# Moving the last upward slot's weight split ahead of the turn's activation and upward sum

## The chip, the cores and the metric

The kernel runs on one core of one Trainium2 chip. The metric is the device time of one execution in microseconds (us). Three executions of the kernel before took 961.09, 961.75 and 963.49 us; the median is 961.75 us.

## The reference, cut to what matters

A block with RMS norms (a mixer of three branches and a feed-forward network), then a second block of two layers (a short convolution, then an attention with forget gates), each with its own feed-forward network. All three networks are the same computation on 256 rows of 1024 features, with 2816 hidden features:

```python
def swiglu(h, w_gate, w_up, w_down):
    return (jax.nn.silu(h @ w_gate) * (h @ w_up)) @ w_down
```

In the first block its result goes through an RMS norm and is added to the stream; in the second it is scaled by a modulation gate, added to a multiple of the stream and layer-normalized.

## The kernel before, in words

Every weight matrix is cut into 146 *slots* of 1 MB. A slot passes through three hands. SyncE loads it (line 338) into one of four landing buffers (`raw`). ScalarE copies it, rounded, to one of four `hi` buffers (`high`, line 781). VectorE subtracts that from the landed weights and writes the remainder to `lo` (`low`, line 1187). TensorE multiplies with both parts, so that nearly full precision comes out of the rounded format. "Split" below means `high` and `low` of one slot together. The activations are split in the same way.

A feed-forward network runs through eleven turns of 256 hidden features (`TURNS` = 11, counted 0 to 10). A turn has a gate slot, an upward slot and a downward slot; "up 10" is the upward slot of the last turn. A gate or upward slot is 32 products of 512 or 256 columns into two PSUM banks (`f_slot`, lines 383 to 386). A downward slot is made in two halves, one for each 128 rows (`t_half`, line 414), and accumulates over all turns. What TensorE leaves of a gate or an upward slot comes in two parts, which have to be added: ScalarE copies one out (`gate_low` line 891, `up_low` line 901), VectorE adds the other (`gate_sum` line 1367, `up_sum` line 1373). Then ScalarE makes the activation (`silu`, line 895), VectorE multiplies (`hidden`, line 1378), and the product is split (`hidden_high` line 905 on ScalarE, `hidden_low` line 1382 on VectorE) for the downward slot. In the networks of the first block and of the convolution layer VectorE also makes a step or two of the modulation (`next_ada`, line 1251) in most turns, from 1 MB tiles that GpSimd loads (line 1760).

Nothing is scheduled by a planner: each engine has one program whose order is written out by hand, and the engines meet at semaphores alone. In its order, TensorE makes gate 9, up 9, gate 10, up 10, the first-half products of down 8, 9 and 10, then the second halves. It starts an upward slot when the slot's `lo` is there (semaphore `w_lo`) and when the sum of the upward slot before it is made (`up_sum`), since both use banks 6 and 7. A gate slot waits in the same way for its `lo` and for the gate sum before. A downward half waits for its `lo` and for the hidden product of its turn (`h_lo`).

`high` waits for the slot's landing, and for TensorE to have used the slot four places earlier in the same `hi` buffer; for up 10 that is down 7, which TensorE makes before gate 9. SyncE sends each load when the `lo` of the slot four places earlier in the same landing buffer is made: up 10's load follows `low` of down 7, down 10's follows `low` of gate 10, and the load of the first slot behind the network follows `low` of up 10.

After the first and second network ScalarE and VectorE go on to split one slot more (the next stage's first), then the norms of the two row halves follow: squares on ScalarE (line 862), the root on GpSimd, sums and scaling on VectorE (lines 1270, 1271 behind the first network; 1287, 1288 behind the others). The third network is followed by the last layer norm and the stores.

Of the kernel before, what the change touches and what calls it, by code (L numbers as in the profile page):

```python
# [326 lines left out]
def gate_bank(turn):  # L327
    return 0 if turn == 1 else 4
# [436 lines left out]
def scalar_program(c):  # L765
    act, sig, t, ps, at, half = c.nc.scalar, c.sig, c.t, c.ps, c.at, c.half
# [9 lines left out]
    def high(n):  # L776
        name, _, place = c.slots[n]
        act.wait_ge(sig(f"w_landed{place}"), c.landings[n])
        if n >= NHL:
            act.wait_ge(sig("w_used"), n - NHL + 1)  # L780
        act.activation(c.hi[:, n % NHL, :], c.raw[:, place, :], ACT.Copy).then_inc(sig("w_hi"), 1)  # L781
# [102 lines left out]
    def feed_forward(n):  # L884

        def gate_low(turn_):
            act.wait_ge(sig("w_used"), at[f"gate{n}.{turn_}"] + 1)
            if turn_:
                act.wait_ge(sig("gate_sum"), n * TURNS + turn_)
            bank = gate_bank(turn_)  # L890
            act.activation(half[:, 0, :, :], ps[:, bank:bank + 2, S:2 * S], ACT.Copy).then_inc(sig("gate_low"), 1)  # L891

        def silu(turn_):
            act.wait_ge(sig("gate_sum"), n * TURNS + turn_ + 1)
            act.activation(c.sig_gate, c.gg[:, 0, :, :], ACT.Silu).then_inc(sig("silu_ok"), 1)

        def up_low(turn_):
            act.wait_ge(sig("w_used"), at[f"up{n}.{turn_}"] + 1)
            if turn_:
                act.wait_ge(sig("up_sum"), n * TURNS + turn_)  # L900
            act.activation(half[:, 1, :, :], ps[:, 6:8, S:2 * S], ACT.Copy).then_inc(sig("up_low"), 1)  # L901

        def hidden_high(turn_):
            act.wait_ge(sig("h_ok"), n * TURNS + turn_ + 1)
            act.activation(c.hs[n][:, turn_ % 4, :, 0, :], c.gg[:, 1, :, :], ACT.Copy).then_inc(sig("h_hi"), 1)

        high(at[f"up{n}.1"])
        act.wait_ge(sig("take_lo"), 4 * (2 * FFN_STAGE[n] + 1) + 4)
        gate_low(0)
        high(at[f"down{n}.0"])  # L910
        silu(0)
        up_low(0)
        high(at[f"gate{n}.2"])
        hidden_high(0)
        gate_low(1)
        silu(1)
        up_low(1)
        hidden_high(1)
        for turn_ in range(2, TURNS - 2):
            high(at[f"up{n}.{turn_}"])  # L920
            high(at[f"down{n}.{turn_ - 1}"])
            gate_low(turn_)
            high(at[f"gate{n}.{turn_ + 1}"])
            silu(turn_)
            up_low(turn_)
            hidden_high(turn_)
        turn_ = TURNS - 2
        high(at[f"up{n}.{turn_}"])
        gate_low(turn_)
        high(at[f"gate{n}.{turn_ + 1}"])  # L930
        silu(turn_)
        up_low(turn_)
        hidden_high(turn_)
        turn_ = TURNS - 1
        high(at[f"up{n}.{turn_}"])
        high(at[f"down{n}.{turn_ - 2}"])
        gate_low(turn_)
        high(at[f"down{n}.{turn_ - 1}"])
        silu(turn_)
        high(at[f"down{n}.{turn_}"])  # L940
        up_low(turn_)
        hidden_high(turn_)
        if n < 2:
            high(at[f"down{n}.{turn_}"] + 1)
# [118 lines left out]
    n = at["c0"]  # L1063
# [102 lines left out]
def vector_program(c):  # L1166
    dve, sig, ps, at, half = c.nc.vector, c.sig, c.ps, c.at, c.half
# [16 lines left out]
    def low(n):  # L1184
        h, place = n % NHL, c.slots[n][2]
        dve.wait_ge(sig("w_hi"), n + 1)
        dve.tensor_tensor(c.lo[:, h, :], c.raw[:, place, :], c.hi[:, h, :].bitcast(F32), ALU.subtract).then_inc(sig("w_lo"), 1)  # L1187
# [55 lines left out]
    def ada_step(q):  # L1243

        chunk, part = divmod(q, PARTS)
        place = ADA_PLACE[q]
        total, bias = c.chunk(chunk)
        dve.wait_ge(sig(f"ada_landed{place}"), 16 * ADA_PLACE[:q + 1].count(place))
        for b in range(2):
            w = c.ada_raw[:, place, b * D:(b + 1) * D]  # L1250
            dve.scalar_tensor_tensor(w, w, 1.0, c.c_row, ALU.mult, ALU.mult,  # L1251
                                     accum_out=total[:, 2 * part + b:2 * part + b + 1]).then_inc(sig("ada_mul"), 1)
        if part == PARTS - 1:
            dve.wait_ge(sig("ada_mul"), 2 * (q + 1))
            dve.scalar_tensor_tensor(total, total, 1.0 if chunk in SCALES else 0.0, bias, ALU.add, ALU.add).then_inc(sig("mods"), 1)
            if chunk in GATES:
                turn_gate(GATES.index(chunk))
# [40 lines left out]
    def residual(stage, part):  # L1298

        tb, add = divmod(part, 2)  # L1300
        if part == 0:
            dve.wait_ge(sig("row0_landed"), 16 * (2 + stage))
            dve.wait_ge(sig("row2_landed"), 16 * (2 + stage))
        if add:
            dve.wait_ge(sig("residual"), 4 * stage + part)
            made = dve.tensor_tensor(c.x_res[:, tb, :], c.scr[tb], c.row_gain[2], ALU.add)
        else:
            made = dve.tensor_tensor(c.scr[tb], c.scr[tb], c.row_gain[0], ALU.mult)
        made.then_inc(sig("residual"), 1)
# [42 lines left out]
    def feed_forward(n):  # L1352

        stage = FFN_STAGE[n]
        ada = iter(range(ADA_AT[stage], ADA_AT[stage] + ADA_TURNS[stage])) if stage in ADA_TURNS else iter(())

        def next_ada():
            q = next(ada, None)
            if q is not None:
                ada_step(q)  # L1360

        def gate_sum(turn_):
            dve.wait_ge(sig("gate_low"), n * TURNS + turn_ + 1)
            if turn_:
                dve.wait_ge(sig("h_lo"), n * TURNS + turn_)
            bank = gate_bank(turn_)
            dve.tensor_tensor(c.gg[:, 0, :, :], ps[:, bank:bank + 2, 0:S], half[:, 0, :, :], ALU.add).then_inc(sig("gate_sum"), 1)  # L1367

        def up_sum(turn_):
            dve.wait_ge(sig("up_low"), n * TURNS + turn_ + 1)  # L1370
            if turn_:
                dve.wait_ge(sig("h_lo"), n * TURNS + turn_)
            dve.tensor_tensor(c.gg[:, 1, :, :], ps[:, 6:8, 0:S], half[:, 1, :, :], ALU.add).then_inc(sig("up_sum"), 1)

        def hidden(turn_):
            dve.wait_ge(sig("up_sum"), n * TURNS + turn_ + 1)
            dve.wait_ge(sig("silu_ok"), n * TURNS + turn_ + 1)
            dve.tensor_tensor(c.gg[:, 1, :, :], c.sig_gate, c.gg[:, 1, :, :], ALU.mult).then_inc(sig("h_ok"), 1)

        def hidden_low(turn_):  # L1380
            dve.wait_ge(sig("h_hi"), n * TURNS + turn_ + 1)
            dve.tensor_tensor(c.hs[n][:, turn_ % 4, :, 1, :], c.gg[:, 1, :, :], c.hs[n][:, turn_ % 4, :, 0, :].bitcast(F32),
                              ALU.subtract).then_inc(sig("h_lo"), 1)

        low(at[f"up{n}.1"])
        gate_sum(0)
        low(at[f"down{n}.0"])
        up_sum(0)
        low(at[f"gate{n}.2"])
        hidden(0)  # L1390
        hidden_low(0)
        next_ada()
        gate_sum(1)
        next_ada()
        up_sum(1)
        hidden(1)
        next_ada()
        hidden_low(1)
        for turn_ in range(2, TURNS - 2):
            low(at[f"up{n}.{turn_}"])  # L1400
            low(at[f"down{n}.{turn_ - 1}"])
            gate_sum(turn_)
            next_ada()
            low(at[f"gate{n}.{turn_ + 1}"])
            up_sum(turn_)
            hidden(turn_)
            next_ada()
            hidden_low(turn_)
            if n and turn_ < 6:
                residual((0, 2)[n - 1], turn_ - 2)  # L1410
        turn_ = TURNS - 2
        low(at[f"up{n}.{turn_}"])
        gate_sum(turn_)
        next_ada()
        low(at[f"gate{n}.{turn_ + 1}"])
        up_sum(turn_)
        hidden(turn_)
        hidden_low(turn_)
        turn_ = TURNS - 1
        low(at[f"up{n}.{turn_}"])  # L1420
        low(at[f"down{n}.{turn_ - 2}"])
        gate_sum(turn_)
        low(at[f"down{n}.{turn_ - 1}"])
        low(at[f"down{n}.{turn_}"])
        up_sum(turn_)
        hidden(turn_)
        hidden_low(turn_)
        if n < 2:
            low(at[f"down{n}.{turn_}"] + 1)
# [142 lines left out]
    n, q = at["c0"], ADA_AT[CONV]  # L1572
# [381 lines left out]
```

## Time and profile before

| what | value |
|---|---|
| three timed executions | 961.09, 961.75, 963.49 us |
| the profiled execution's own time | 956.9 us |
| its span, first to last instruction | 955.6 us |
| busy share of the span: PE, PEld, DVE, ACT, POOL | 95%, 81%, 77%, 51%, 8% |
| mean granted TensorE clock | 0.987 |
| HBM traffic over the span | 234 GB/s |

PE is TensorE's products, PEld its weight loads, DVE VectorE, ACT ScalarE, POOL GpSimd, SP SyncE. The span is measured between instructions of the core; the execution's own time has 1.3 us more around it. A line number in a row is that of the kernel; many of them are helpers that several stages share, so a row is told apart by its time. The three networks end near 321, 609 and 947 us of the span.

In a timeline row the first number is the start and the second the duration, both in us; "xN" says that N like instructions in a row are merged, and the bracket says how long the engine had been idle and what ended that. "issue" in the chain is time in which an engine waited for nothing that the profile shows.

### The profile page before, as it was taken

How to read it: one execution, taken by the hardware profiler on the slowest of the kernel's cores; microseconds unless marked ns; L12 is line 12 of the kernel's file. 1: busy time of each engine (PE TensorE's matmuls, PEld its weight loads, DVE VectorE, ACT ScalarE, POOL GpSimd, SP SyncE). 2: the span in 40 equal slices, each digit the busy share in tenths (PEclk: the TensorE clock that was granted, in tenths of full speed). 3: DMA queues.
4: the chain of work that ended last, by engine and by line, in shares of the span. 5: the costliest groups of instructions: out<-in, count | busy, mean ns of one | idle time of the engine just before them, and what ended most of it. 6: DMA issues, size and time to landing. Idle time of an engine off the chain costs nothing.

```text
span 955.6 us, 12866 instructions
## 1 busy us (share of the span) xinstructions
PE 903.5 (95%) x5152; PEld 775.6 (81%) x5152; DVE 738.4 (77%) x987; ACT 487.4 (51%) x641; POOL 72.8 (8%) x152
## 2 busy tenths in 40 slices
PE   5999979999999999998999999999999799999996
PEld 4899859888888888878888888778876698888885
DVE  5677766978787789977989887789787778675555
ACT  5677545544445545455544445575564554454451
POOL 5000020000010010002100010020000101000000
PEclk9999998999999999999999999999999999999999
DMA  6645747998885587647888885456635766556421
GB/s 238 237 144 204 267 139 281 325 328 307 334 300 180 228 303 269 220 176 282 313 323 314 328 298 202 155 171 242 231 139 193 310 244 237 194 197 233 176 88 45
DMA packets 33547, 224.44 MB, mean 235 GB/s; under 512 B 4224, under 2 KB 4752, under 8 KB 7504
## 3 DMA queue, kind: packets, MB, share of 16 engines
q1 hardware_dynamic: 22208, 155.33, 44.0%
q0 software_dynamic: 10960, 67.92, 20.1%
q8 instruction: 41, 0.67, 0.3%
q10 hardware_dynamic: 320, 0.37, 0.1%
q14 instruction: 18, 0.15, 0.0%
HBM read 222.54 MB, written 1.06 MB: 234 GB/s over the span
## 4 chain that ended last, share of the span: by engine, by line
PE 63%; DVE 18%; ACT 7%; issue 6%; DMA 4%; POOL 1%; SPq 0%; ACTq 0%; DVEq 0%
PE ps L384 22%; PE ps L414 19%; PE ps L383 10%; DVE lo L1187 5%; PE ps L436 4%; ACT hi L781 3%; DVE landing L1251 3%; DMA landing<-in_weights 2%; PE ps L400 2%; DMA landing<-in_ada 2%; PE ps L386 1%; PE ps L480 1%; DVE work L1288 1%; DVE work L1287 1%; PE ps L402 1%
## 5 line engine op out<-in xcount | busy, mean ns | idle before, releaser
L1187 DVE TENSOR_TENSOR lo<-landing,hi 128x2048 fp32r<-128x2048 f32 x146 | 331.5, 2286 | 50.1 <-ACT hi L781 49.8
L384 PE MATMUL ps<-xs_a,hi 128*128 128x512 f32 x816 | 282.9, 396 | 2.5 <-DVE lo L1187 2.5
L781 ACT ACTIVATE hi<-landing 128x2048 fp32r<-128x2048 f32 x146 | 275.6, 1906 | 9.9 <-DMA landing<-in_weights 8.2
L383 PE MATMUL ps<-xs_a,lo 128*128 128x256 f32 x714 | 199.1, 279 | 0.0
L384 PEld LDWEIGHTS ps<-xs_a,hi 128*128 128x128 f32 x816 | 147.6, 188 | 32.4 <-issue 4.2
L383 PEld LDWEIGHTS ps<-xs_a,lo 128*128 128x128 f32 x714 | 134.6, 189 | 4.6
L1251 DVE SCALAR_TENSOR_TENSOR landing<-landing,work 128x1024 f32<-128x1024 f32 x112 | 132.3, 1218 | 6.5 <-DMA landing<-in_ada 6.5
L414 PE MATMUL ps<-hi,xs_b 128*128 128x512 f32 x480 | 134.2, 392 | 2.4 <-DVE work L1367 1.2
L384 PE MATMUL ps<-xs_b,hi 128*128 128x512 f32 x368 | 127.9, 397 | 1.4 <-DVE lo L1187 1.4
L414 PEld LDWEIGHTS ps<-hi,xs_b 128*128 128x128 f32 x480 | 89.2, 188 | 21.9 <-issue 2.1
L383 PE MATMUL ps<-xs_b,lo 128*128 128x256 f32 x322 | 89.8, 279 | 0.0
L414 PE MATMUL ps<-hi,xs_a 128*128 128x512 f32 x304 | 84.8, 392 | 2.4 <-DVE lo L1187 1.7
L891 ACT ACTIVATE half<-ps 128x512 f32<-128x512 f32 x33 | 19.7, 597 | 122.7 <-PE ps L384 114.8
L384 PEld LDWEIGHTS ps<-xs_b,hi 128*128 128x128 f32 x368 | 66.6, 188 | 15.2 <-issue 2.4
L414 PE MATMUL ps<-lo,xs_b 128*128 128x512 f32 x240 | 74.0, 390 | 0.0
L414 PEld LDWEIGHTS ps<-hi,xs_a 128*128 128x128 f32 x304 | 56.5, 188 | 15.7 <-issue 3.2
L400 PE MATMUL ps<-xs_a,hi 128*128 128x256 f32 x320 | 63.5, 300 | 4.1 <-DVE lo L1187 2.9
L1367 DVE TENSOR_TENSOR work<-ps,half 128x512 f32<-128x512 f32 x33 | 22.8, 690 | 54.3 <-ACT half L891 54.1
L1760 POOL DMA_DIRECT2D landing<-in_ada x56 | 30.1, 538 | 428.1 <-DVE landing L1251 427.9
L383 PEld LDWEIGHTS ps<-xs_b,lo 128*128 128x128 f32 x322 | 60.7, 189 | 2.1
L400 PEld LDWEIGHTS ps<-xs_a,hi 128*128 128x128 f32 x320 | 53.8, 205 | 6.6 <-DVE lo L1187 3.4
L901 ACT ACTIVATE half<-ps 128x512 f32<-128x512 f32 x33 | 19.7, 597 | 67.3 <-PE ps L384 66.4
(262 smaller groups left out, 1187.0 us busy)
## 6 DMA issues: line engine op xcount, KB each, us to landing
landing<-in_weights SPq DMA_DIRECT2D x146, 1024.0 KB, 5.8
landing<-in_ada POOLq DMA_DIRECT2D x56, 1024.0 KB, 5.3
work<-gate_rows POOLq DMA_DIRECT2D x4, 512.0 KB, 4.3
work<-in_ln_g POOLq DMA_DIRECT2D x4, 512.0 KB, 5.2
work<-in_ln_b POOLq DMA_DIRECT2D x4, 512.0 KB, 7.1
x_res<-in_x SPq DMA_DIRECT2D x2, 512.0 KB, 4.7
work<-in_moba_bias POOLq DMA_DIRECT2D x1, 1024.0 KB, 5.2
out<-x_res SPq DMA_DIRECT2D x4, 256.0 KB, 2.1
```

Source lines behind the costliest of these rows:

```text
L383: pe.matmul(out[:, 0:S], lo[:, h, w], xs[:, k, 0, :], start=False, stop=False)
L384: last = pe.matmul(out, hi[:, h, w], xs[:, k, :, :].rearrange("p a n -> p (a n)"), start=(k == 0), stop=(k == KB - 1))
L400: pe.matmul(out[:, :, tok], hi[:, h, w], xs[:, k, :, tok], start=(tb == 0 and k == 0), stop=False, skip_group_check=True)
L414: last = pe.matmul(ps[:, base + 2 * tb + side, :], xs[:, k0 + k, xpart, tok], w, start=first and k == 0 and xpart == 0 and wpart is hi, st ...
L436: last = pe.matmul(out, weights, xs[:, k, xpart, :], start=(k == 0 and n == 0), stop=(k == KB - 1 and n == 2))
L781: act.activation(c.hi[:, n % NHL, :], c.raw[:, place, :], ACT.Copy).then_inc(sig("w_hi"), 1)
L891: act.activation(half[:, 0, :, :], ps[:, bank:bank + 2, S:2 * S], ACT.Copy).then_inc(sig("gate_low"), 1)
L901: act.activation(half[:, 1, :, :], ps[:, 6:8, S:2 * S], ACT.Copy).then_inc(sig("up_low"), 1)
L1187: dve.tensor_tensor(c.lo[:, h, :], c.raw[:, place, :], c.hi[:, h, :].bitcast(F32), ALU.subtract).then_inc(sig("w_lo"), 1)
L1251: dve.scalar_tensor_tensor(w, w, 1.0, c.c_row, ALU.mult, ALU.mult, accum_out=total[:, 2 * part + b:2 * part + b + 1]).then_inc(sig("ada_mu ...
L1367: dve.tensor_tensor(c.gg[:, 0, :, :], ps[:, bank:bank + 2, 0:S], half[:, 0, :, :], ALU.add).then_inc(sig("gate_sum"), 1)
L1760: pool.dma_start(c.ada_raw[:, place, :].rearrange("p (k n) -> p k n", k=2), t["ada"][q].rearrange("p (k n) -> p k n", k=2)).then_inc(sig(f ...
```

## The change

In both engines' programs, in turn 9 of each network (`turn_ = TURNS - 2`), the split of up 10 moves from the start of turn 10 to directly behind the split of gate 10. ScalarE's `high` now stands ahead of turn 9's `silu`, `up_low` and `hidden_high`. VectorE's `low` now stands ahead of turn 9's `up_sum`, `hidden` and `hidden_low`. Nothing else changes; the loads and TensorE's program are the same.

```diff
@@ scalar_program, feed_forward @@
         high(at[f"up{n}.{turn_}"])
         gate_low(turn_)
         high(at[f"gate{n}.{turn_ + 1}"])
+        high(at[f"up{n}.{turn_ + 1}"])
         silu(turn_)
         up_low(turn_)
         hidden_high(turn_)
         turn_ = TURNS - 1
-        high(at[f"up{n}.{turn_}"])
         high(at[f"down{n}.{turn_ - 2}"])
         gate_low(turn_)
@@ vector_program, feed_forward @@
         gate_sum(turn_)
         next_ada()
         low(at[f"gate{n}.{turn_ + 1}"])
+        low(at[f"up{n}.{turn_ + 1}"])
         up_sum(turn_)
         hidden(turn_)
         hidden_low(turn_)
         turn_ = TURNS - 1
-        low(at[f"up{n}.{turn_}"])
         low(at[f"down{n}.{turn_ - 2}"])
         gate_sum(turn_)
         low(at[f"down{n}.{turn_ - 1}"])
```

## Rows read from the trace of the kernel before

**Rows 1.** The page's part 4: share of the last-ending chain by engine.
```profile
PE 63%; DVE 18%; ACT 7%; issue 6%; DMA 4%; POOL 1%; SPq 0%; ACTq 0%; DVEq 0%
```

**Rows 2.** Waits of TensorE over the span: us in total, times, longest.
```profile
PE ps L384 <- DVE lo L1187: 3.9, 5, 1.4
```

**Rows 3.** Timeline of TensorE around up 10, in the first, second and third network.
```profile
305.78 0.40 PE L384 MATMUL ps<-xs_a,hi 128*128 128x512 f32 x1
306.98 0.47 PE L384 MATMUL ps<-xs_a,hi 128*128 128x512 f32 x1 [0.81 <-DVE lo L1187]
...
312.41 0.40 PE L384 MATMUL ps<-xs_a,hi 128*128 128x512 f32 x1
312.64 0.62 PE L414 MATMUL ps<-hi,xs_b 128*128 128x512 f32 x2
...
594.48 0.40 PE L384 MATMUL ps<-xs_a,hi 128*128 128x512 f32 x1
595.16 0.47 PE L384 MATMUL ps<-xs_a,hi 128*128 128x512 f32 x1 [0.29 <-DVE lo L1187]
...
922.95 0.40 PE L384 MATMUL ps<-xs_b,hi 128*128 128x512 f32 x1
924.78 0.47 PE L384 MATMUL ps<-xs_b,hi 128*128 128x512 f32 x1 [1.43 <-DVE lo L1187]
```

**Rows 4.** Timeline of VectorE, turns 9 and 10 of the first and third network.
```profile
297.91 2.28 DVE L1187 TENSOR_TENSOR lo<-landing,hi 128x2048 fp32r<-128x2048 f32 x1
300.61 0.69 DVE L1373 TENSOR_TENSOR work<-ps,half 128x512 f32<-128x512 f32 x1 [0.42 <-ACT half L901]
...
304.54 4.50 DVE L1187 TENSOR_TENSOR lo<-landing,hi 128x2048 fp32r<-128x2048 f32 x2 [1.12 <-ACT hi L781]
...
316.46 0.69 DVE L1382 TENSOR_TENSOR xs_b<-work,xs_b 128x512 fp32r<-128x512 f32 x1 [0.70 <-ACT xs_b L905]
...
914.63 2.29 DVE L1187 TENSOR_TENSOR lo<-landing,hi 128x2048 fp32r<-128x2048 f32 x1 [1.11 <-ACT hi L781]
918.42 0.69 DVE L1373 TENSOR_TENSOR work<-ps,half 128x512 f32<-128x512 f32 x1 [1.50 <-ACT half L901]
...
922.34 4.49 DVE L1187 TENSOR_TENSOR lo<-landing,hi 128x2048 fp32r<-128x2048 f32 x2 [1.11 <-ACT hi L781]
```

**Rows 5.** Timeline of VectorE, the same turns and the first norm of the second network.
```profile
586.64 2.25 DVE L1187 TENSOR_TENSOR lo<-landing,hi 128x2048 fp32r<-128x2048 f32 x1
588.80 0.68 DVE L1373 TENSOR_TENSOR work<-ps,half 128x512 f32<-128x512 f32 x1
...
592.72 4.49 DVE L1187 TENSOR_TENSOR lo<-landing,hi 128x2048 fp32r<-128x2048 f32 x2 [1.12 <-ACT hi L781]
...
609.39 1.22 DVE L1287 TENSOR_TENSOR work<-ps,work 128x1024 f32<-128x1024 f32 x1
```

**Rows 6.** Timeline of ScalarE: splits of gate 10 and down 10 (first network), down 10 (second).
```profile
294.88 1.91 ACT L781 ACTIVATE hi<-landing 128x2048 fp32r<-128x2048 f32 x1
...
310.21 1.90 ACT L781 ACTIVATE hi<-landing 128x2048 fp32r<-128x2048 f32 x1
...
598.39 1.91 ACT L781 ACTIVATE hi<-landing 128x2048 fp32r<-128x2048 f32 x1
```

**Rows 7.** The chain that ended last, behind the first and the third network.
```profile
321.00 1.13 ACT work L862 x2
...
930.63 16.34 PE ps L414 x72
```

**Rows 8.** Weight loads: one issue, all 146 to landing, two close issues and theirs.
```profile
276.10 0.33 SPq L338 DMA_DIRECT2D landing<-in_weights  x1
...
DMA to landing us min/median/max: 4.6/5.8/12.9
...
891.41 2.53 SPq L338 DMA_DIRECT2D landing<-in_weights  x2
DMA to landing us min/median/max: 4.9/5.7/6.4
```

## The prediction, made before the changed kernel ran

> **What bounds the kernel.** I read the chain that ended last first. TensorE carries 63% of it and VectorE 18% [rows 1]: inside the networks TensorE runs without a break, and around them VectorE decides. A change to the order of ScalarE's and VectorE's work can therefore pay only where TensorE stands still for them, or where VectorE itself is the chain. So the second view is TensorE's waits: it waited for a weight remainder in front of a gate or upward slot five times in the whole run, 3.9 us together [rows 2]. The third is TensorE's timeline, which tells where. Three of the five waits stand in front of up 10, one in each network: 0.81, 0.29 and 1.43 us [rows 3]. The other two stand in front of gate 10, whose split the change does not touch.
>
> What such a wait costs is read from start to start. When TensorE goes on without a wait, the next slot's first product starts 0.23 us after the last slot's last one (312.41 to 312.64) [rows 3]. Up 10 could thus have started at 305.78 + 0.23 = 306.01 in the first network and started at 306.98: 0.97 us. In the second it is 595.16 - 594.71 = 0.45, in the third 924.78 - 923.18 = 1.60 [rows 3]. Together 3.02 us; that is all there is to win in front of up 10.
>
> **Part by part: the removed place.** Before, VectorE splits up 10 as the first of a pair, up 10 and down 8 [rows 4, 5], the rows with x2; the pair takes 4.49 us and one alone 2.28, so a second split costs 2.21 us on top. Up 10's remainder is ready 2.2 us after the pair starts, and that is what TensorE waits for: 304.54 + 2.3 = 306.84, 0.14 us ahead of TensorE's start [rows 3, 4].
>
> **The new place, ScalarE.** ScalarE's copy of gate 10 runs from 294.88 for 1.91 us [rows 6]; up 10's copy follows at about 296.8 and ends near 298.6. It needs up 10 landed: the load went out at 276.10, and even the longest of all 146 loads took 12.9 us [rows 8], so it is there by 289.0. The buffer is free, because gate 9's copy out stands ahead of it in ScalarE's order and TensorE made down 7 before gate 9. The activation behind it goes 1.9 us later and so ends near 299.2; the product that needs it comes only behind the upward sum, at 300.61 + 0.69 or later [rows 4]. Cost nothing; its cover is that sum, and without it up to 1.9 us a network would show.
>
> **The new place, VectorE.** This is the one place where the change can cost. Up 10's remainder (2.21 us) now stands directly ahead of the upward sum of turn 9, and the sum, the product, its split and the split of down 8 are queued behind it. Before the sum VectorE was idle 0.42 us in the first network, 1.50 in the third and not at all in the second [rows 4, 5]. So the sum starts later by 2.21 - 0.42 = 1.79, by 0.71 and by 2.21 us. TensorE does not notice that by itself: up 10 needs the sum, which then ends near 303.0, 591.7 and 919.8, ahead of 306.01, 594.71 and 923.18.
>
> What follows the sum takes the same steps as before. From the sum's start to the next split it was 304.54 - 300.61 = 3.93 us, 592.72 - 588.80 = 3.92 and 922.34 - 918.42 = 3.92 [rows 4, 5]. That next split is now down 8's, no longer up 10's. It starts at 300.61 + 1.79 + 3.93 = 306.33 against 304.54 + 2.21 = 306.75 before: 0.42 earlier. In the second network 588.80 + 2.21 + 3.92 = 594.93 against 592.72 + 2.21 = 594.93: nothing. In the third 918.42 + 0.71 + 3.92 = 923.05 against 924.55: 1.50 earlier. What VectorE gains is just the idle time that the split now fills. Everything behind it on VectorE (gate sum 10, down 9, down 10, upward sum 10, the last product's split) shifts by these 0.42, 0.00 and 1.50.
>
> **What it brings, network by network.** *First:* up 10 starts 0.97 earlier. Down 10's first half then needs the last hidden split: TensorE gets there 306.01 + 5.66 (306.98 to 312.64) + two halves at 2.72 = 317.11 (a half is 16.34 / 6 [rows 7]); the split ends at 316.46 + 0.69 - 0.42 = 316.73 [rows 4]. In time by 0.4 us, so the 0.97 holds to the end of the first half, where the chain turns to the squares at 321.00 [rows 7]. Each later step waits for a step before it, loads included, so I carry 0.97 through.
>
> *Second:* up 10 starts 0.45 earlier, but the chain behind this network does not come from TensorE. The last first-half product would end without a further wait at 595.16 + 5.66 + 3 x 2.72 = 608.98; the norm's first step starts only at 609.39, with no idle time in front of it [rows 5], behind VectorE's own queue. That queue shifts by 0.00. So 0 us; the ends are 0 and 0.45, and I take 0.
>
> *Third:* up 10 starts 1.60 earlier, and behind it stand only the 16.34 us of downward halves, without a wait, and the last norm [rows 7]. The last hidden split goes 1.50 earlier too, so nothing new comes late. 1.60 us.
>
> **Sum:** 0.97 + 0 + 1.60 = 2.57 us. The profiled execution took 956.9 us, which would become 954.3. The median of the three timed runs is 961.75, 4.85 above the profiled one; I take the same 2.57 off it and get **959.2 us**, 0.27% less.
>
> The Trainium skill would count otherwise: "Perfetto Trace Analysis", Optimization Strategy, has you find the gaps of the most-contended engine and remove what blocks it, by which all three waits would be won, 3.02 us instead of 2.57. The trace agrees for two networks; in the second VectorE's queue speaks against it [rows 5].
>
> **Rivals.**
>
> *All three waits come back,* 3.02 us: 958.7. For it: TensorE is the busiest engine and each wait is in its timeline. Against it: the norm's row without idle time [rows 5], and VectorE's exact zero there. Chance 0.15.
>
> *Only the third network pays,* 1.60 us: 960.2. The first network's 0.97 could be eaten before it reaches the convolution layer, whose first steps also wait for loads. For it: the margin of 0.4 us at down 10's first half is small, and a hundredth or two on each of six steps narrows it. Against it: everything behind is released by the program's own steps. Chance 0.15.
>
> *A transfer comes late: slower.* The load of the first slot behind the network is released by up 10's remainder, and so goes out some 4 us earlier, 2.2 us behind down 10's load, which follows gate 10's remainder (at 300.2 and 588.9 [rows 4, 5]). Up to now it went out when down 10 had landed or nearly so. If it slows down 10's load, ScalarE's copy of down 10 waits, with upward sum 10 behind it. It decides from the point where down 10 lands after 310.21 - 0.42 = 309.8 or after 598.39 [rows 6], 9.6 and 9.5 us after issue. At the longest load of the run, 12.9 us [rows 8], the lateness is 3.3 and 3.4 us. The first network would lose its 0.97 and, past the 0.4 us of margin, 2.9 - 0.97 = 1.9 against before; the second 3.4; the third, which has no slot behind it, still wins 1.60. Net 1.9 + 3.4 - 1.6 = 3.7 slower: 965.5. Against it: two loads issued 2.2 us apart landed after 4.9 and 6.4 us, so the later one paid, not the earlier [rows 8]. Chance 0.05.
>
> *The change does nothing measurable,* 961.75: up 10 meets another wait at the same time. Against it: the sum it needs ends 3 us ahead. Chance 0.05.
>
> **How the numbers follow.** The forecast (2.57 us) has 0.60, the rivals 0.15, 0.15, 0.05 and 0.05. About 0.3%, or 2.9 us, is what a measurement of this kernel can tell from no change. The forecast lies just inside it: of its 0.60 I count 0.23 as faster, since three timed runs differ by 0.66 us below and 1.74 us above their median. Of the all-three case 0.10 is faster, of the third-only case 0.02. That makes faster 0.35, slower 0.05, within 0.3% the rest, 0.60. The range goes from the all-three case less the runs' own spread, 958.7 - 0.7, with half a microsecond for sizes of mine that are short, 957.5, to the third-only case plus the spread above, 960.2 + 1.7 = 961.9.
>
> **What would show it.** Right: no wait in front of up 10 in any network; in TensorE's waits the five become two, both in front of gate 10; VectorE's upward sum of turn 9 directly behind two merged splits of about 4.49 us, 1.8, 2.2 and 0.7 us later than before against gate 10's split; down 8's split alone with the 1.1 us wait ahead of it; the norm behind the second network the same distance from gate 9 as before; the third network's halves 1.6 us earlier. Wrong: a wait of down 10's first half on the last hidden split, a ScalarE copy that waits for a landing in turn 10, or gate 10 starting later than before. If the time falls by over 3.1 us, something outside up 10's waits was won; if it does not fall, the first and the third network's waits came back elsewhere.

## The result, and the profile after

Eighteen executions of the changed kernel have a median of 954.98 us (948.74 to 958.09), eighteen of the kernel before 960.55 (957.18 to 963.49). The ratio is 0.9941, 95% interval 0.9927 to 0.9955: 5.6 us faster, about twice the 2.57 us of the forecast, and outside its range.

The profiled executions tell another story. The changed kernel's took 954.19 us against 956.9 us, 2.7 less, the size of the forecast (in part by luck, as is shown further down). So there are two questions: did the steps come out as worked out, and where do the other 3 us come from, which the two profiles don't show? First the page of the kernel after: span, busy times, the chain by engine.

```profile
span 952.9 us, 12866 instructions
...
PE 901.9 (95%) x5152; PEld 774.9 (81%) x5152; DVE 738.4 (77%) x987; ACT 487.9 (51%) x641; POOL 72.9 (8%) x152
...
PE 70%; DVE 13%; ACT 7%; issue 5%; DMA 3%; POOL 1%; SPq 0%; DVEq 0%; ACTq 0%
```

The work is the same, TensorE's part of the chain larger. Next TensorE's waits for a remainder in front of a gate or upward slot, in the kernel after.

```profile
PE ps L384 <- DVE lo L1187: 1.4, 2, 1.0
```

Five waits [rows 2] became two, both in front of gate 10 (0.41 and 1.03 us). Now TensorE's timeline after, the end of gate 10 and of up 10 in the first network, and gate 10's end in the other two.

```profile
306.51 0.63 PE L384 MATMUL ps<-xs_a,hi 128*128 128x512 f32 x2
...
312.10 0.40 PE L384 MATMUL ps<-xs_a,hi 128*128 128x512 f32 x1
312.34 0.62 PE L414 MATMUL ps<-hi,xs_b 128*128 128x512 f32 x2
...
595.02 0.63 PE L384 MATMUL ps<-xs_a,hi 128*128 128x512 f32 x2
...
921.95 0.63 PE L384 MATMUL ps<-xs_b,hi 128*128 128x512 f32 x2
```

There is no bracket left in front of up 10. Its first product is now merged with gate 10's last one into one row of two, where a row of its own with an idle time stood before [rows 3]. Now VectorE's timeline after, turns 9 and 10 and the first norm step (the last network ends in L1287 as the second does).

```profile
295.77 0.69 DVE L1367 TENSOR_TENSOR work<-ps,half 128x512 f32<-128x512 f32 x1 [4.32 <-ACT half L891]
...
298.66 4.49 DVE L1187 TENSOR_TENSOR lo<-landing,hi 128x2048 fp32r<-128x2048 f32 x2
303.07 0.69 DVE L1373 TENSOR_TENSOR work<-ps,half 128x512 f32<-128x512 f32 x1
...
306.99 2.29 DVE L1187 TENSOR_TENSOR lo<-landing,hi 128x2048 fp32r<-128x2048 f32 x1 [1.11 <-ACT hi L781]
...
322.91 1.28 DVE L1270 SCALAR_TENSOR_TENSOR work<-ps,small,work 128x1024 f32<-128x1024 f32 x1 [2.10 <-POOL small L1769]
...
583.63 0.69 DVE L1367 TENSOR_TENSOR work<-ps,half 128x512 f32<-128x512 f32 x1 [4.52 <-ACT half L891]
...
587.18 4.45 DVE L1187 TENSOR_TENSOR lo<-landing,hi 128x2048 fp32r<-128x2048 f32 x2
591.55 0.69 DVE L1373 TENSOR_TENSOR work<-ps,half 128x512 f32<-128x512 f32 x1
...
609.94 1.22 DVE L1287 TENSOR_TENSOR work<-ps,work 128x1024 f32<-128x1024 f32 x1
...
911.83 0.69 DVE L1367 TENSOR_TENSOR work<-ps,half 128x512 f32<-128x512 f32 x1 [4.82 <-ACT half L891]
913.63 4.49 DVE L1187 TENSOR_TENSOR lo<-landing,hi 128x2048 fp32r<-128x2048 f32 x2 [1.11 <-ACT hi L781]
918.04 0.68 DVE L1373 TENSOR_TENSOR work<-ps,half 128x512 f32<-128x512 f32 x1
...
921.95 2.29 DVE L1187 TENSOR_TENSOR lo<-landing,hi 128x2048 fp32r<-128x2048 f32 x1 [1.11 <-ACT hi L781]
...
936.24 1.22 DVE L1287 TENSOR_TENSOR work<-ps,work 128x1024 f32<-128x1024 f32 x1 [3.87 <-PE ps L414]
```

Two splits of 4.45 to 4.49 us together now stand ahead of the upward sum (L1373), and down 8's split stands alone behind its 1.11 us wait. A start alone can't be compared with one of before, because the two executions had drifted apart by up to a microsecond before they reached a network. Distances within a network can. Their other ends are in VectorE's timeline of the kernel before, the gate sum of turn 9 and the norm steps that were not among the rows above:

```profile
295.02 0.69 DVE L1367 TENSOR_TENSOR work<-ps,half 128x512 f32<-128x512 f32 x1 [4.32 <-ACT half L891]
...
323.22 1.28 DVE L1270 SCALAR_TENSOR_TENSOR work<-ps,small,work 128x1024 f32<-128x1024 f32 x1 [2.66 <-POOL small L1769]
...
583.09 0.69 DVE L1367 TENSOR_TENSOR work<-ps,half 128x512 f32<-128x512 f32 x1 [4.52 <-ACT half L891]
...
912.83 0.69 DVE L1367 TENSOR_TENSOR work<-ps,half 128x512 f32<-128x512 f32 x1 [4.82 <-ACT half L891]
...
938.93 1.23 DVE L1287 TENSOR_TENSOR work<-ps,work 128x1024 f32<-128x1024 f32 x1 [3.98 <-PE ps L414]
```

| from the gate sum of turn 9 to the first norm step | before | after | difference | forecast |
|---|---|---|---|---|
| first network | 28.20 | 27.14 | -1.06 | -0.97 |
| second network (norm at 609.39 [rows 5]) | 26.30 | 26.31 | 0.01 | 0 |
| third network | 26.10 | 24.41 | -1.69 | -1.60 |

Together -2.74 us where -2.57 was forecast. Inside the networks the reasons hold; what the medians show beyond that lies outside.

### The profile page after: what moved, and what is told of

The parts are those of the page before. It is cut to its first block, busy times and chain, and to the rows that moved or that the text cites. A ratio compares the mean times of both kernels' runs of the same rounds, so it can differ in the third digit from the quotient of the medians.

```text
span 952.9 us, 12866 instructions
## 1 busy us (share of the span) xinstructions
PE 901.9 (95%) x5152; PEld 774.9 (81%) x5152; DVE 738.4 (77%) x987; ACT 487.9 (51%) x641; POOL 72.9 (8%) x152
## 3 DMA queue, kind: packets, MB, share of 16 engines
HBM read 222.54 MB, written 1.06 MB: 235 GB/s over the span
## 4 chain that ended last, share of the span: by engine, by line
PE 70%; DVE 13%; ACT 7%; issue 5%; DMA 3%; POOL 1%; SPq 0%; DVEq 0%; ACTq 0%
PE ps L384 26%; PE ps L414 20%; PE ps L383 11%; DVE lo L1187 3%; ACT hi L781 3%; PE ps L400 3%; DMA landing<-in_weights 3%; PE ps L436 2%; DVE landing L1251 2%; PE ps L386 2%; PE ps L402 1%; PE ps L480 1%; DVE work L1288 1%; DVE work L1287 1%; ACT xs_a L803 1%
## 5 line engine op out<-in xcount | busy, mean ns | idle before, releaser
L891 ACT ACTIVATE half<-ps 128x512 f32<-128x512 f32 x33 | 19.7, 598 | 121.7 <-PE ps L384 114.9
L384 PEld LDWEIGHTS ps<-xs_b,hi 128*128 128x128 f32 x368 | 66.6, 188 | 13.4 <-issue 0.7
L1367 DVE TENSOR_TENSOR work<-ps,half 128x512 f32<-128x512 f32 x33 | 22.8, 691 | 53.1 <-ACT half L891 53.1
L414 PEld LDWEIGHTS ps<-lo,xs_b 128*128 128x128 f32 x240 | 45.1, 188 | 9.6
```

The source lines that it names most:

```text
L384: last = pe.matmul(out, hi[:, h, w], xs[:, k, :, :].rearrange("p a n -> p (a n)"), start=(k == 0), stop=(k == KB - 1))
L414: last = pe.matmul(ps[:, base + 2 * tb + side, :], xs[:, k0 + k, xpart, tok], w, start=first and k == 0 and xpart == 0 and wpart is hi, st ...
```

## The experiments

**Two theories.** The runs list the mean granted TensorE clock of each execution, and it differs from one to the next: 0.979 to 0.989 in the 94 executions of the kernel before that the runs below list, 0.982 to 0.994 in the 18 of the one after. The time goes with it: the fastest execution of the kernel after, 948.74 us, had 0.994 and the slowest, 958.09, had 0.982. The *clock* theory: the change is worth its 2.6 us in the networks, and the rest is a higher granted clock elsewhere. The *direct* theory: something else of the change itself is worth 3 us in every execution, but not in the two that were profiled. The first four expectations call them Theory 1 and Theory 2. Theory 1 still takes the higher clock for a chance draw, not for something that the change brings about; that it comes because the stages behind a network start a microsecond earlier was said only after those four runs.

**Each network by itself.** The kernel before again, and three kernels that make the change in one network only (here the first; the same for `low`).

```diff
+        if n in (0,):
+            high(at[f"up{n}.{turn_ + 1}"])
         silu(turn_)
...
-        high(at[f"up{n}.{turn_}"])
+        if n not in (0,):
+            high(at[f"up{n}.{turn_}"])
```

> The kernel before, unchanged, against itself: it shows how far two sets of executions of one program differ, and how the time of an execution goes with its granted clock. Both theories: ratio 1.000 within 0.2%. Theory 1 (the change is worth its waits, some 2.6 us, and the other 3 us of the 5.6 measured are a different draw of low-clock stretches): executions of the kernel before at a granted clock of 0.985 to 0.987 take some 2.6 us more than executions of the changed one at the same clock (956 to 959 us). Theory 2 (the changed kernel is 5.6 us faster at any clock): 959 to 961 us there.

> The split of up 10 is moved in the first network alone. Theory 1: 1.0 us less than before (ratio 0.999), no wait in front of up 10 there, the squares behind it 1.0 us nearer to the gate sum of turn 9. Theory 2, that the gain grows behind the network: 2 us or more (ratio 0.998 or less).

> The split of up 10 is moved in the second network alone. Theory 1: no change (ratio 1.000), since VectorE's queue behind it does not shift; from the gate sum of turn 9 to the first norm step 26.3 us, as before. Rival (all three waits count): 0.45 us less. Theory 2: 1.5 us less or more, by something that the trace does not show as a wait.

> The split of up 10 is moved in the third network alone. Theory 1: 1.6 us less (ratio 0.9983). Theory 2: 3 us less or more (ratio 0.997 or less).

| kernel | median us | ratio to before, 95% interval | mean clock |
|---|---|---|---|
| before again | 960.62 | 1.0006 (0.9990 to 1.0021) | 0.9818 |
| first network only | 955.11 | 0.9948 (0.9928 to 0.9967) | 0.9879 |
| second only | 960.67 | 1.0002 (0.9986 to 1.0017) | 0.9818 |
| third only | 959.53 | 0.9988 (0.9972 to 1.0005) | 0.9820 |

The second network gives nothing, as forecast. Its interval could hide 0.45 us, but its profile shows 26.31 us from the gate sum of turn 9 to the norm (586.19 to 612.50), as before. The third gives 1.1 us; its interval holds the forecast's 1.60 (0.9983), and no change too. The first gives 5.0 us by its ratio, five times what its wait was worth, and it is the only one of the four whose clock rose. So Theory 1 as it was recorded, 1.0 us and a chance draw, is out: the extra comes with the change, and with the clock. The question put to the kernel before again, how long its executions take at a clock of 0.985 to 0.987, stayed open there, since none of those 42 executions had such a clock. The third network has only the last norm and the stores behind it, and it stays at its own size. Where the first network's extra lies is read stage by stage, far behind that network. The windows view of the kernel before again, and under it of the kernel with the first network only; columns: stretch, its length, busy us of PE, PEld, DVE, ACT and POOL, granted clock, DMA share, GB/s.

```profile
140.00:156.00 16.00, 11.59 (x75) 11.39 (x75) 9.56 (x13) 6.90 (x13) 3.55 (x5) 0.79 0.70 250
424.00:444.00 20.00, 16.35 (x100) 15.08 (x99) 14.85 (x25) 10.41 (x20) 5.23 (x9) 0.83 0.49 158
712.00:736.00 24.00, 22.88 (x102) 16.79 (x101) 18.69 (x53) 14.95 (x41) 0.54 (x1) 0.79 0.37 132
744.00:776.00 32.00, 27.04 (x151) 23.59 (x152) 23.42 (x41) 15.28 (x24) 3.46 (x6) 0.95 0.79 304
```

```profile
140.00:156.00 16.00, 11.59 (x85) 11.39 (x84) 10.06 (x14) 7.51 (x13) 3.55 (x5) 0.89 0.66 238
424.00:444.00 20.00, 16.32 (x124) 15.02 (x123) 14.61 (x26) 12.52 (x21) 5.23 (x9) 1.00 0.56 191
712.00:736.00 24.00, 22.14 (x127) 16.67 (x126) 19.46 (x42) 13.38 (x30) 2.14 (x4) 1.00 0.38 132
744.00:776.00 32.00, 27.07 (x186) 24.86 (x185) 23.60 (x32) 20.32 (x28) 3.24 (x6) 0.95 0.72 280
```

The second stretch lies between the first and the second network, the third at the end of the attention. At the full clock (1.00) TensorE makes 124 and 127 products there, at 0.83 and 0.79 only 100 and 102. The clock not granted in the four stretches is 16 x 0.21 + 20 x 0.17 + 24 x 0.21 + 32 x 0.05 = 13.4 us in the one execution and 16 x 0.11 + 32 x 0.05 = 3.4 in the other. These are stretches picked for the difference. Over the whole span 18.3 and 11.4 us were not granted; the second execution has low stretches of its own near 20 and 948 us. The spans are 961.9 and 953.5. How such a stretch begins is plain in TensorE's timeline, here that of the kernel before again.

```profile
721.74 0.44 PE L708 MATMUL ps<-minus_f,pick 128*128 128x384 f32 x1 [1.12 <-DVE landing L1659]
...
724.57 0.69 PE L708 MATMUL ps<-minus_f,pick 128*128 128x384 f32 x1
...
727.00 0.69 PE L708 MATMUL ps<-minus_f,pick 128*128 128x384 f32 x1
```

The same product of 384 columns takes 0.44 us, and a few small products behind a 1.12 us wait it takes 0.69. In finer windows the clock reads 1.00 up to 724 us and 0.50 from 728 to 732, the lower of the two levels (1.2 of 2.4 GHz). The kernel with the first network only has the same wait, in the same place of the program, and stays at full clock:

```profile
717.92 0.44 PE L708 MATMUL ps<-minus_f,pick 128*128 128x384 f32 x1 [1.10 <-DVE landing L1665]
...
721.95 0.44 PE L708 MATMUL ps<-minus_f,pick 128*128 128x384 f32 x1
```

(The VectorE line in that bracket stands six further down.) And so does the kernel before itself, in its first profile:

```profile
718.28 0.44 PE L708 MATMUL ps<-minus_f,pick 128*128 128x384 f32 x1 [1.11 <-DVE landing L1659]
...
722.32 0.44 PE L708 MATMUL ps<-minus_f,pick 128*128 128x384 f32 x1
```

So neither the wait nor the program alone decides it. What differs between the two executions of one kernel is when the wait comes, and what the stretches before it were like; the runs don't separate these.

Where the time goes is plain from the gate sums (L1367; L1370 where one network alone is changed), here those of turn 10 of the second network and turn 0 of the third, in the kernel before again and in the one with the first network only:

```profile
600.55 0.68 DVE L1367 TENSOR_TENSOR work<-ps,half 128x512 f32<-128x512 f32 x1
...
777.53 0.69 DVE L1367 TENSOR_TENSOR work<-ps,half 128x512 f32<-128x512 f32 x1 [0.40 <-ACT half L891]
```

```profile
596.75 0.68 DVE L1370 TENSOR_TENSOR work<-ps,half 128x512 f32<-128x512 f32 x1
...
769.07 0.69 DVE L1370 TENSOR_TENSOR work<-ps,half 128x512 f32<-128x512 f32 x1
```

| us of the profiled execution | before | before again | first network only | third only |
|---|---|---|---|---|
| start to gate sum 0, first network | 153.14 | 155.04 | 154.43 | 155.37 |
| gate sum 0 to 10, first network | 155.81 | 155.77 | 155.27 | 155.81 |
| on to gate sum 0, second network | 132.94 | 134.50 | 131.80 | 133.37 |
| gate sum 0 to 10, second network | 155.24 | 155.24 | 155.25 | 155.24 |
| on to gate sum 0, third network | 174.06 | 176.98 | 172.32 | 176.98 |
| gate sum 0 to 10, third network | 155.56 | 155.58 | 155.58 | 153.98 |
| on to the end | 28.85 | 28.79 | 28.85 | 28.75 |

The networks take the same time in all four, but for the change's own part. The 6.3 us between the two executions of the kernel before lie ahead of the networks and between them, and so do 8.0 of the 8.4 us between the kernel before again and the one with the first network only (0.6, 2.7 and 4.7 us; of the 2.7, half a microsecond is the change's own, which comes behind gate sum 10).

**The shift taken back, and the shift without the change.** If the extra comes from a shift, it should go when overwritten products make up for the shift, and come when work is put into the kernel before. Four products of 512 columns (0.9 us) go ahead of a gate slot's own, in turn 5: in the changed kernel, of the first network and, in another kernel, of the second; and in the kernel before, four or ten (0.9 or 2.3 us), of the first.

```diff
@@ f_slot @@
+        if name == "gate0.5":
+            for _ in range(4):
+                pe.matmul(ps[:, bank, :], hi[:, h, 0:P], xs[:, 0, :, :].rearrange("p a n -> p (a n)"), start=True, stop=True)
```

> The changed kernel, with 4 products added at the head of gate 5 in the first network (their result is overwritten), 0.23 us each: the 0.9 us that the change takes out of the first network is put back, by TensorE itself, ahead of it. Clock theory (the extra 3 to 4 us come from fewer low-clock stretches behind the first network, because everything behind it comes 1 us earlier): the mean granted clock falls back from 0.986 to about 0.982 and the time to 958.5 to 960 us, as with the third network's move alone. Direct theory (the move itself saves more than its wait): clock 0.986, 955.9 us.

> The kernel before, with 10 such products added there, 2.3 us of plain extra work and no move. Direct theory: 2.3 us more than before, 962.5 to 963 us, clock 0.982. Clock theory: the low-clock stretches behind the first network move too, so the clock changes, by up to 0.006 either way, and the time is anywhere from 958 to 966 us, but not 2.3 us above before at the same clock as before.

> The kernel before, with 4 such products, 0.9 us of extra work. Direct theory: 961.2 to 961.5 us, clock 0.982. Clock theory: the clock changes; a time of over 962.5 or under 960 us.

> The changed kernel, with 4 such products at the head of gate 5 in the second network: what lies between the first and the second network keeps its earlier time, what lies behind the second gets back 0.9 us. Direct theory: 955.9 us, clock 0.986. Clock theory: if the attention stage's low-clock stretches were the ones saved, 958.5 to 960 us and clock near 0.983; if those in front of the second network were, 956 to 957.

| kernel | median us | ratio to before, 95% interval | mean clock |
|---|---|---|---|
| changed, 0.9 us added in the first network | 957.67 | 0.9970 (0.9950 to 0.9990) | 0.9837 |
| before, 2.3 us added | 958.87 | 0.9989 (0.9968 to 1.0011) | 0.9866 |
| before, 0.9 us added | 958.97 | 0.9986 (0.9965 to 1.0007) | 0.9856 |
| changed, 0.9 us added in the second network | 955.00 | 0.9937 (0.9916 to 0.9957) | 0.9882 |

More work did not make the kernel before measurably slower: with 2.3 us added its interval ends at 1.0011, and 2.3 us on top of the 960.84 measured beside it would be 1.0024. The clock rose and paid for it. Its profiled execution took 158.05 us from gate sum 0 to 10 of the first network, 2.28 more than before again, and 132.34 and 172.44 us from there to the second and from the second to the third network, 2.2 and 4.5 us less. The same 0.9 us cost the changed kernel 2.7 us of its median in the first network (957.67 against 954.98), with part of the clock lost again, and nothing in the second, where the clock did not fall. A direct effect of the change alone can't do the former: the place of the split is the same in both. Not all of it came as the clock theory had it, though. With 0.9 us added in the first network the clock fell about halfway back, to 0.9837, and the time stayed under the 958.5 us that was expected. With 0.9 us in the second network the time, 955.00, is in neither of that theory's ranges and nearest to the direct theory's 955.9. The range given for 2.3 us of added work, 958 to 966 us, was too wide to test much.

**All executions together.** Time not granted is (1 - clock) x time: about 17.5 us in a mean execution of the kernel before (0.9817 over 94), 13.2 in the changed kernel's 18 (0.9862). A line through the executions of all kernels, with a level for each kernel and one slope for all, gives 0.81 us of time for each us not granted (95%: 0.73 to 0.89). The difference in clock is then worth (17.5 - 13.2) x 0.81 = 3.5 us. What is left at equal clock, against the kernel before: the change -2.1 us (+-0.8), first network only -0.6 (+-1.1), second only +0.1 (+-0.8), third only -0.9 (+-0.8), the kernel before with 2.3 us added +2.6 (+-0.9) and with 0.9 us added +1.0 (+-0.8), the changed kernel with 0.9 us added -1.3 (+-0.8) in the first network and -1.1 (+-1.2) in the second. Each agrees, within its error, with what was taken out or put in.

The Trainium skill, "TensorE: Matmul & The Clock Gate", section Terms, puts the penalty of throttled time at that time multiplied by the share of the clock not passed, which would be a slope of 1. Here it is 0.81: nearly all of it, a little less.

**The waits filled.** If stretches at the lower clock follow TensorE's waits, overwritten products in those waits should take the stretches out of both kernels, and leave the change with its own 2.6 us. They go into the waits on the norms: 34, 24 and 22 products of 256 columns ahead of the three networks, 9 and 7 of 512 columns ahead of the transposes of two first halves.

```diff
@@ first_slots, behind the first half of names[1] @@
+        fill(names[1], banks[2], xs, {FFN0: 34, FFN1: 24, FFN2: 22}.get(stage, 0))
@@ ahead of two waits on the first halves' norms @@
+    t_fill("w_out768", 6, xs_b, 9)
     pe.wait_ge(sig("normed"), 3)
...
+    t_fill("fo3", 6, xs_a, 7)
     pe.wait_ge(sig("normed"), 9)
```

> The kernel before, with TensorE kept at work in the waits on the norms that stand in front of the three networks: 34, 24 and 22 products of 256 columns (about 0.12 us each) ahead of the transposes of each network's second row half, and 9 and 7 of 512 columns (0.23 us) ahead of those of the first half in the first and third. Their results are overwritten, and they take a little less time than the waits that they fill. Clock theory: fewer low-clock stretches, mean clock from 0.982 to 0.988 or more, and the time falls by 3 to 6 us although nothing is removed. Direct theory, without a part for the clock: no change, or some tenths of a us more.

> The changed kernel with the same added products. Clock theory: the clock is near the one of the kernel before with the same products, and the two differ by the waits in front of up 10 alone, 2.6 to 2.8 us; the faster of all versions so far, 950 to 953 us. If the move itself saved 5 us, the two filled kernels differ by 5 us.

> The filled kernel before once more, for more executions beside the next one. Clock near 0.992, mean time 954 to 956 us.

> The filled changed kernel once more. Clock theory: over both pairs of runs the filled kernels differ by 2.6 us in the mean, give or take 1. If the move itself saved 5 us: by 5 us.

| kernel | median us | ratio to before, 95% interval | mean clock |
|---|---|---|---|
| before, filled | 954.80 | 0.9938 (0.9914 to 0.9963) | 0.9917 |
| changed, filled | 954.20 | 0.9910 (0.9883 to 0.9936) | 0.9922 |
| before, filled, again | 956.83 | 0.9951 (0.9933 to 0.9970) | 0.9897 |
| changed, filled, again | 952.73 | 0.9900 (0.9879 to 0.9921) | 0.9917 |

TensorE's waits in the kernel before again, and under it in the filled kernel before (its lines stand 15 further down):

```profile
PE ps L471 <- DVE work L1296: 9.0, 5, 3.2
...
PE ps L471 <- DVE work L1275: 6.7, 2, 4.4
PE ps L384 <- DVE lo L1187: 4.0, 5, 1.4
```

```profile
PE ps L384 <- DVE lo L1202: 4.0, 5, 1.4
PE ps L471 <- DVE work L1311: 2.9, 5, 0.8
...
PE ps L471 <- DVE work L1290: 0.6, 2, 0.3
```

TensorE is merely busy while it waits: 15.7 us became 3.5, and the waits for a remainder, those in front of up 10 among them, are all still there (4.0 us, 5). The norms come no sooner after one another, 12.27 us apart for the two row halves ahead of the first network against 12.26, but from the second of them to the first gate sum it is 13.95 us (136.26 to 150.21) in place of 16.61 (138.43 to 155.04). The windows view of the filled kernel before, in the first, second and fourth stretch of above:

```profile
140.00:156.00 16.00, 15.67 (x131) 15.47 (x131) 10.32 (x14) 10.56 (x15) 3.55 (x5) 1.00 0.82 302
424.00:444.00 20.00, 19.65 (x162) 19.16 (x162) 14.22 (x20) 12.07 (x17) 5.23 (x9) 1.00 0.59 221
...
744.00:776.00 32.00, 30.39 (x220) 27.90 (x219) 24.63 (x35) 19.11 (x29) 2.67 (x4) 1.00 0.70 259
```

All three at 1.00. In the profile of the second set of executions of this kernel (span 957.5 us) these three are at 1.00 again, but the third stretch, at the end of the attention, where no products were added, is at 0.79. Products that compute nothing make the kernel before 0.5 to 0.6% faster, without any change to the order of the splits. With the waits filled, the mean of 13 executions of the kernel before is 955.7 us and of 12 of the changed one 952.5: 3.2 us between them (95%: 1.1 to 5.3), in place of 5.6. The mean clocks (0.9908 and 0.9919) still differ by about 1.1 us not granted, worth 0.9; without that it is 2.3. The change's own 2.6 us fits both, but the interval alone does not rule out the 5 us of the direct theory. Two of these expectations were missed: the changed filled kernel's median, 954.20, lies above 950 to 953 us, and the filled kernel before came back at a mean of 956.9 us and 0.9897, not 954 to 956 and 0.992. Nor do the filled kernels fit the line of above: at equal clock they lie at +2.1 us (+-1.0) and, changed, -0.2 (+-1.1). The filling won 8.7 us of granted time and 4.9 us of time; whether the added products cost something, or the low clock cost less where TensorE waited anyway, no run shows. The changed and filled kernel is the fastest version that ran, about 1% below the kernel before.

## Why the prediction was right and wrong

**Right, step by step.** Up 10's waits: counted from the gate sum of turn 9 to up 10's first product (gate 10's last plus 0.23), it starts 0.99, 0.45 and 1.60 us earlier; 0.97, 0.45 and 1.60 were forecast. Upward sum of turn 9: 303.07 - 295.77 = 7.30 against 300.61 - 295.02 = 5.59 us before, 1.71 later (forecast 1.79); in the second network 591.55 - 583.63 = 7.92 against 588.80 - 583.09 = 5.71, 2.21 later (2.21); in the third 6.21 against 5.59, 0.62 later (0.71). Down 8's split: 11.22 us behind the gate sum, where the second of the pair stood at 306.75 - 295.02 = 11.73, so 0.51 earlier (0.42). In the third, 1.60 earlier (1.50): it starts at 921.95, 10.12 behind the gate sum, against 924.55 - 912.83 = 11.72. The second network's 0.00 through VectorE's queue: 0.01, and 26.31 us again when it is changed alone. In this network the rule of the Trainium skill, "Perfetto Trace Analysis", Optimization Strategy, to go by the gaps of the most-contended engine, would have counted 0.45 us too much; the measurement decides against it here. One step the prediction left out: on ScalarE the upward slot's copy-out (L901) also stands behind the moved split, and the sum needs it. It cost nothing, since 2.68 us of waiting for TensorE stood ahead of it, of which 0.87 are left.

**The rivals.** *All three waits come back* is out by the second network, *only the third network pays* by the first, and *nothing measurable* by the ratio. The prediction's own sign, a fall of over 3.1 us means that something outside up 10's waits was won, is what came. *A transfer comes late* didn't happen: ScalarE's timeline of the kernel after shows no landing that down 10's copy waits for.

```profile
295.63 3.71 ACT L781 ACTIVATE hi<-landing 128x2048 fp32r<-128x2048 f32 x2
...
310.45 1.91 ACT L781 ACTIVATE hi<-landing 128x2048 fp32r<-128x2048 f32 x1
...
320.70 1.03 ACT L862 ACTIVATE work<-ps 128x1024 f32<-128x1024 f32 x1 [2.21 <-PE ps L414]
```

Down 10's copy starts 14.68 us behind the gate sum of turn 9, against 310.21 - 295.02 = 15.19 before [rows 6]; up 10's copy stands directly behind gate 10's, as forecast.

**Wrong: the step from the profile to the median.** "The median of the three timed runs is 961.75, 4.85 above the profiled one; I take the same 2.57 off it" gave 959.2 us where 954.98 was measured. It treats those 4.85 us as a constant. They were not: in the kernel after the median lies 0.8 us above the profiled execution. The profiled execution of before had a clock of 0.987, where its executions have 0.982 in the mean. It was one without the low-clock stretches near 430 and 724 us that the profile of the same kernel taken again shows. So the profile that the sum was made on lacked the stretches that most executions of before have, as their mean clock says, and that the kernel after has less of: 0.986 in the mean, and 1.00 in both stretches of its one profile. "Each later step waits for a step before it, loads included, so I carry 0.97 through" failed with it: 0.97 us of earlier start was worth 5 us in the median, because the later stages then ran at the full clock for longer (0.9879 against 0.9818). No rival had the clock as its mechanism. A hint was there to see: a mean clock of 0.987 beside timed runs 0.5% above the profiled one.

That the two profiles of the result differ by just the forecast's size, 2.7 us, is in part luck. The profiled execution of the kernel after took 0.77 us longer up to gate sum 0 of the first network (153.91 against 153.14). From gate sum 10 there to the second network it took 0.30 longer (133.24 against 132.94), though half a microsecond of the change's own comes in that stretch, and from the second network to the third 1.57 shorter (172.49 against 174.06), where nothing was changed. The three cancel.

**Still open.** What decides whether a given wait is followed by the low clock was not settled. The same 1.1 us wait at the same place of the program was followed by it in one execution and not in another, of the same kernel too; 0.9 us of work added upstream raised the clock in the kernel before and lowered it in the changed one. The runs show that a shift of about a microsecond changes it, not by which rule, so the 3 us beyond the change's own are luck of position: another edit upstream may lose them again. Whether the filled kernels hang on it less is not shown; the executions of the kernel before, filled, still range from 950.55 to 959.59 us.

## What to carry to other kernels

Before you carry a sum from one profile to a median, compare the granted clock of the profiled execution with that of the others; if they differ, the profile may lack a part of the time that the change moves. Two profiles are best compared stage by stage: here the networks repeated to 0.1 us, and the stretches between them did not. Price an edit at equal clock, and test a gain that is larger than its mechanism by adding harmless work upstream: if the time does not rise, you are looking at the clock. Where the busiest engine must wait for a norm, products that are overwritten in that wait can be worth more than removing a wait elsewhere.

## What was not expected of the hardware

- 2.3 us of added products left the median where it was (0.9989, 0.9968 to 1.0011), since the clock went from 0.982 to 0.987.
- Executions of one kernel differ by 9.4 us with their clock (948.74 us at 0.994, 958.09 at 0.982).
- Two executions of the kernel before took 155.24 us each through the second network and 174.06 and 176.98 us from there to the third.
- Some 0.5 to 0.6% came from products whose results are thrown away; the waits that they fill are 1 to 4.4 us long.
